# A four-layer hybrid decoder on eight cores: layer-norm statistics with per-partition operands, scan states copied by ScalarE, an output block moved, and the last merge done tile by tile

## What was changed

- `stats`: three immediate tensor-scalar forms on POOL (negated mean, mean square, mean) replace two; the square and the subtraction become one tensor-scalar with two operands per partition, and the last product becomes a tensor-scalar with one. Six instructions remain six; four dependent steps remain where there were five.
- The copies of the scan states leave DVE's `chain` and become `keep_state` on ACT: for chunk c it runs in step c + 1, after `scale_block` and before the wait for `d_p`; for the last chunk it runs in j = 0, after the tanh. ACT waits for the scan there, and for its own copies (`a_hc`) before it overwrites `tx`.
- ACT evicts `xc` before it copies the convolution state, not after; DVE waits for the new `a_xc`.
- In odd halves (tiles of 384 columns) the eighth block goes into c = 7 rather than j = 0, and PE makes g1 and g2 of j = 0 and 1 before yr of j = 0.
- In half 7 the last merge step (j = 7) runs tile by tile: PE makes yr and yc of a tile in turn, DVE merges each tile, and an output block waits for the tiles that hold its columns.

```diff
-    if h == 0:
+    if late_block(h) is None:
         for kinds in (("g1", "g2"), ("yr", "yc")):
             out += [(k, j, t) for j in range(2) for k in kinds for t in T]
         first = 2
     for j in range(first, NCH):
         out += [("g1", j, t) for t in T] + [("g2", j, t) for t in T]
+        if by_tile(h, j):
+            out += [(k, j, t) for t in T for k in ("yr", "yc")]
+            continue
...
+def by_tile(h, j):
+    return h == NH - 1 and j == NCH - 1
...
-    return first_block(h) + c if c < n - 1 else None
+    return first_block(h) + c if c < min(n, NCH) else None
...
 def late_block(h):
-    return None if h == 0 else first_block(h) + NB[(h - 1) % 2] - 1
+    return last_block(h) if h > 0 and NB[(h - 1) % 2] > NCH else None
...
-                    e.wait_ge(d_m, 8 * src + 8)
+                    e.wait_ge(d_m, 8 * src + 8 + (col // TN[1] if src == NH - 1 else 0))
...
+            def keep_state(s):
+                h, c = s // 8, s % 8
+                e.wait_ge(d_sc, s + 1)
+                if h % 2 == 0:
+                    e.activation(out=sout[:, c, 6:22], in_=s8(tx[:, 896:1024])[:, :, 7], func=AF.Identity)
+                    e.activation(out=hcar[:, c:c + 1], in_=tx[:, 895:896], func=AF.Identity).then_inc(a_hc, 1)
+                else:
+                    e.activation(out=sout[:, c, 0:1], in_=tx[:, WID[1] - 1:WID[1]],
+                                 func=AF.Identity).then_inc(a_hc, 1)
...
-                            e.activation(out=sout[:, c, 22:70].rearrange("p (s k) -> p s k", k=3),
-                                         in_=s8(flat(n)[:, 896:1024])[:, :, 5:8], func=AF.Identity,
-                                         bias=par(l, 0, c)).then_inc(a_c4, 1)
                             e.activation(out=xc[:, 0:896], in_=flat(n)[:, 0:896], func=AF.Identity, bias=bb,
                                          scale=w3)
                             e.activation(out=s11(xc[:, 899:1075])[:, :, 0:8], in_=s8(flat(n)[:, 896:1024]),
-                                         func=AF.Identity, bias=bb, scale=w3).then_inc(ev["xr"], 1)
+                                         func=AF.Identity, bias=bb, scale=w3).then_inc(a_xc, 1)
+                            e.activation(out=sout[:, c, 22:70].rearrange("p (s k) -> p s k", k=3),
+                                         in_=s8(flat(n)[:, 896:1024])[:, :, 5:8], func=AF.Identity,
+                                         bias=par(l, 0, c)).then_inc(ev["xr"], 1)
...
                     scale_block(normed_at(h, c))
+                    if c > 0:
+                        keep_state(s - 1)
                     if s > 0:
+                        e.wait_ge(a_hc, s)
                         e.wait_ge(d_p, s)
...
+                    if j == 0:
+                        keep_state(8 * h + 7)
                     if j < 2:
                         sumsq(normed_at(h, 8 + j))
                         scale_block(normed_at(h, 8 + j))
...
                 e.wait_ge(d_sc, s + 1)
-                if not odd:
-                    if c == 0 and l > 0:
-                        e.wait_ge(s_so, 16 * l)
-                    e.tensor_copy(out=hcar[:, c:c + 1], in_=tx[:, 895:896])
-                    e.tensor_copy(out=sout[:, c, 6:22], in_=s8(tx[:, 896:1024])[:, :, 7])
-                else:
-                    e.tensor_copy(out=sout[:, c, 0:1], in_=tx[:, W - 1:W])
...
+                    if by_tile(h, j):
+                        for t in range(NT[odd]):
+                            v = slice(t * N, (t + 1) * N)
+                            for kind, buf in (("yr", b1), ("yc", b2)):
+                                n = GI[(h, kind, j, t)]
+                                e.wait_ge(full, n + 1)
+                                e.scalar_tensor_tensor(out=buf[:, v], in0=buf[:, v], scalar=1.0,
+                                                       in1=ps[:, n % 8, 0:N], op0=ALU.add,
+                                                       op1=ALU.mult).then_inc(ev[kind], 1)
+                            e.wait_ge(ev["yc"], EV[(h, "yc", j, t)])
+                            e.tensor_tensor(out=mb[:, j, v], in0=b1[:, v], in1=b2[:, v],
+                                            op=ALU.add).then_inc(d_m, 1)
+                        continue
...
+                after(e.tensor_scalar(out=st[:, 4:5], in0=st[:, 0:1], scalar1=1.0 / D, scalar2=0.0, op0=ALU.mult,
+                                      op1=ALU.add))
                 ordered()
-                after(e.tensor_tensor(out=st[:, 4:5], in0=st[:, 2:3], in1=st[:, 2:3], op=ALU.mult))
-                ordered()
-                after(e.tensor_tensor(out=st[:, 5:6], in0=st[:, 3:4], in1=st[:, 4:5], op=ALU.subtract))
+                after(e.tensor_scalar(out=st[:, 5:6], in0=st[:, 2:3], scalar1=st[:, 4:5], scalar2=st[:, 3:4],
+                                      op0=ALU.mult, op1=ALU.add))
                 ordered()
                 after(e.tensor_tensor(out=st[:, 6:7], in0=st[:, 5:6], in1=mhalf[:], op=ALU.pow))
                 ordered()
-                e.tensor_tensor(out=st[:, 7:8], in0=st[:, 2:3], in1=st[:, 6:7], op=ALU.mult).then_inc(g_st, 1)
+                e.tensor_scalar(out=st[:, 7:8], in0=st[:, 6:7], scalar1=st[:, 2:3], scalar2=0.0,
+                                op0=ALU.mult, op1=ALU.add).then_inc(g_st, 1)
```

More of the change, by code:

```diff
@@ L78, in block_at, with last_block @@
     n = NB[(h - 1) % 2]
-    return first_block(h) + c if c < n - 1 else None
+    return first_block(h) + c if c < min(n, NCH) else None
+def last_block(h):
+    return first_block(h) + NB[(h - 1) % 2] - 1
 def late_block(h):
-    return None if h == 0 else first_block(h) + NB[(h - 1) % 2] - 1
+    return last_block(h) if h > 0 and NB[(h - 1) % 2] > NCH else None
 def normed_at(h, i):
@@ L111, in runs @@
     nt = 2 if kind == "o" else NT[h % 2]
-    if kind in ("ga", "gx"):
+    if kind in ("ga", "gx") or kind in ("yr", "yc") and by_tile(h, c):
         return [(GI[(h, kind, c, t)], 1, t) for t in range(nt)]
@@ L222, in build_nc @@
         a_mu = sem("mult_ready")
-        a_c4 = sem("conv4_state")
+        a_xc = sem("conv4_tap3")
         a_lq = sem("sumsq_ready")
         a_ln = sem("scaled_block")
+        a_hc = sem("states_copied")
         d_par = sem("derived_dve")
@@ L357, in prog_pe @@
                 elif h >= 2:
-                    last = late_block(h - 1)
+                    last = last_block(h - 1)
                     for i in (last - 1, last):
@@ L453, in prog_act @@
                         if odd:
-                            if t0 + m == 3:
+                            ins = e.activation(out=cols(xc, t0, m, N), in_=banks(n, m, N), func=AF.Identity,
+                                               bias=bb, scale=w3)
+                            if t0 + m < 3:
+                                ins.then_inc(ev["xr"], 1)
+                            else:
+                                ins.then_inc(a_xc, 1)
                                 e.activation(out=sout[:, c, 1:4], in_=ps[:, (n + m - 1) % 8, N - 3:N],
-                                             func=AF.Identity, bias=par(l, 0, c)).then_inc(a_c4, 1)
-                            e.activation(out=cols(xc, t0, m, N), in_=banks(n, m, N), func=AF.Identity, bias=bb,
-                                         scale=w3).then_inc(ev["xr"], 1)
-                        else:
-                            e.activation(out=sout[:, c, 22:70].rearrange("p (s k) -> p s k", k=3),
-                                         in_=s8(flat(n)[:, 896:1024])[:, :, 5:8], func=AF.Identity,
-                                         bias=par(l, 0, c)).then_inc(a_c4, 1)
+                                             func=AF.Identity, bias=par(l, 0, c)).then_inc(ev["xr"], 1)
+                        else:
                             e.activation(out=xc[:, 0:896], in_=flat(n)[:, 0:896], func=AF.Identity, bias=bb,
@@ L609, in chain @@
                 else:
+                    e.wait_ge(a_hc, s - 7)
                     e.tensor_tensor_scan(out=tx[:, 0:W], data0=av[:, 0:W], data1=tx[:, 0:W],
@@ L631, in prog_dve @@
                     e.wait_ge(a_xr, s + 1)
-                    e.wait_ge(ev["xr"], EV[(h, "xr", c, NT[odd] - 1)])
+                    e.wait_ge(a_xc, s + 1)
                     e.wait_ge(g_h4, s + 1)
@@ L723, in prog_dve @@
                         cast_block(normed_at(h, 7 + j))
+                    if by_tile(h, j):
+                        e.wait_ge(ev["g2"], EV[(h, "g2", j, NT[odd] - 1)])
+                        e.wait_ge(ev["g1"], EV[(h, "g1", j, NT[odd] - 1)])
+                        for t in range(NT[odd]):
[10 more added lines that the diff above has]
+                        continue
                     for kind, gk, buf in (("yr", "g1", b1), ("yc", "g2", b2)):
@@ L732, in prog_dve @@
                     if j == 0 and h > 0:
-                        e.wait_ge(full, full_at(h, "o", late_block(h)))
+                        e.wait_ge(full, full_at(h, "o", last_block(h)))
```

(6 more changed lines are left out.)

4 lines of the change are left out of this document (2 added, 2 removed).

## What the kernel has to compute

```python
def _layer(x, ...):                                  # 4 layers, D = 1024
    z = x @ w_in + b_in
    xr, gr, cb, cc, ch, gc, g_rnn, g_conv = split(z)
    xr_c = causal_dwconv4(xr) + conv4_b
    r, i = sigmoid(xr_c @ w_rg_a + b), sigmoid(xr_c @ w_rg_x + b)   # 8 diagonal blocks
    a = exp(-8 * r * softplus(-lam));  b = sqrt(1 - a*a) * i * xr_c
    hs = scan(h = a_t * h + b_t)                     # last h is an output (state)
    y_rnn  = (hs * silu(gr)) @ w_rnn_out
    v      = causal_dwconv3(cc * ch)
    y_conv = (cb * v * silu(gc)) @ w_conv_out
    m   = sigmoid(g_rnn) * y_rnn + sigmoid(g_conv) * y_conv
    x   = layernorm(ALPHA * x + m @ w_out)
```

## Where the time went without the edit

| | us |
|---|---|
| median of three runs | 2732.22 |
| the profiled execution, its own time | 2732.26 |
| its span, slowest core | 2730.5 |
| span of the other cores | 2726.1 to 2729.9 |
| busy in the span: PE | 2664.8 (98%) |
| DVE | 1685.4 (62%) |
| ACT | 1348.4 (49%) |
| POOL | 1010.3 (37%) |
| mean granted clock of PE, as a share of full speed | 0.997 |

### Profiler output for the unedited kernel

One profiled execution on the slowest core, in us unless ns is written; L12 is line 12 of the kernel. 1 busy time (PEld: TensorE's weight loads), 2 busy tenths in 40 slices (PEclk: granted clock), 3 DMA queues, 4 the chain that ended last, 5 costly groups with the idle time before them and its releaser, 6 DMA issues.

```text
span 2730.5 us, 41430 instructions; the slowest of 8 cores (2726.1 to 2730.5 us)
## 1 busy us (share of the span) xinstructions
PE 2664.8 (98%) x14208; PEld 1386.1 (51%) x14208; DVE 1685.4 (62%) x1575; ACT 1348.4 (49%) x1561; POOL 1010.3 (37%) x1239
## 2 busy tenths in 40 slices
PE   7999999999999999999999999999999999999997
PEld 2444455555444455556544445555654444555563
DVE  4773378833788248873388725886348862578525
ACT  4662276721667136762267514665136651566413
POOL 2220046510465306541055522553116651255303
PEclk9999999999999999999999999999999999999998
DMA  9846345682467945676246792656626679254552
GB/s 163 132 69 106 61 70 101 104 142 47 77 109 123 172 71 86 108 114 125 47 85 113 118 181 40 108 105 109 119 39 103 110 133 168 39 94 90 98 105 85
DMA packets 125625, 277.85 MB, mean 102 GB/s; under 512 B 61808, under 2 KB 61808, under 8 KB 124912
## 3 DMA queue, kind: packets, MB, share of 16 engines
q0 software_dynamic: 50112, 182.74, 44.9%
q1 hardware_dynamic: 75312, 92.47, 13.3%
HBM read 407.19 MB, written 37.32 MB: 163 GB/s over the span
## 4 chain that ended last, share of the span: by engine, by line
PE 81%; DVE 7%; ACT 5%; issue 5%; DMA 1%; POOL 1%; DVEq 0%; ACTq 0%; POOLq 0%
PE ps L324 73%; PE ps L350 7%; DVE xc L635 2%; PE ps L337 2%; DVE tx L607 1%; DMA xb_a<-xch 1%; ACT L508 1%; ACT av L508 1%; DVE ub L664 1%; DVE tx L600 1%; ACT ta L510 1%; ACT xr L439 1%; ACT xc L463 1%; DVE pb L622 1%; ACT sgc L496 0%
## 5 line engine op out<-in xcount | busy, mean ns | idle before, releaser
L324 PE MATMUL ps<-xb_b,wring 128*128 128x384 bf16 x6144 | 1019.1, 326 | 1.2 <-DVE ub L660 1.2
L324 PE MATMUL ps<-xb_a,wring 128*128 128x512 bf16 x4096 | 908.2, 380 | 34.8 <-DVE ub L671 16.2
L324 PEld LDWEIGHTS ps<-xb_b,wring 128*128 128x128 bf16 x6144 | 599.0, 98 | 404.0 <-issue 5.7
L324 PEld LDWEIGHTS ps<-xb_a,wring 128*128 128x128 bf16 x4096 | 399.1, 98 | 527.7 <-issue 55.5
L635 DVE SCALAR_TENSOR_TENSOR xc<-xr,parT,xc 128x1072 f32<-128x1072 bf16 (+1 forms) x192 | 264.3, 1376 | 250.6 <-ACT xc L465 118.8
L785 POOL DMA_DIRECT2D wring<-wall x319 | 183.2, 582 | 486.6 <-PE ps L324 442.9
L350 PE MATMUL ps<-wo,mb 128*128 128x512 bf16 x1088 | 246.3, 381 | 3.2 <-DVE mb L734 3.2
L823 POOL TENSOR_SCALAR stat<-stat 128x1 f32<-128x1 f32 x68 | 28.5, 419 | 591.9 <-ACT xo L415 591.9
L324 PE MATMUL ps<-pb,wring 128*128 128x384 bf16 (+1 forms) x1280 | 245.8, 347 | 0.7 <-issue 0.7
L324 PE MATMUL ps<-qb,wring 128*128 128x384 bf16 (+1 forms) x1280 | 245.8, 347 | 0.0
L500 ACT ACTIVATE ta<-ps,der 128x384 f32<-128x384 f32 (+1 forms) x160 | 100.1, 626 | 217.3 <-DVE pb L622 140.5
(11 more groups left out here) (129 smaller groups left out, 2989.7 us busy)
## 6 DMA issues: line engine op xcount, KB each, us to landing
wring<-wall POOLq DMA_DIRECT2D x319, 512.0 KB, 11.9
xres<-xblk SPq DMA_DIRECT2D x51, 512.0 KB, 3.9
xblk<-xres SPq DMA_DIRECT2D x47, 512.0 KB, 9.1
xblk<-xtok SPq DMA_DIRECT2D x17, 512.0 KB, 8.5
wo<-wout POOLq DMA_DIRECT2D x16, 512.0 KB, 23.4
y<-xblk SPq DMA_DIRECT2D x13, 512.0 KB, 3.9
gbt<-gb SPq DMA_DIRECT2D x4, 1024.0 KB, 39.7
xb_b<-xch POOLq DMA_DIRECT2D x3, 768.0 KB, 22.6
```

The costliest lines, as they stand in the source:

```text
L324: ins = e.matmul(ps[:, n % 8, 0:N], wring[:, un % NSLOT, half, k, :], src[:, t, k, :] if src is xb[h % 2] else src[:, k, t * N:(t + 1) * N ...
```

## A guess before measuring

PE's stream was taken as the bound nearly everywhere, so only its idle time could return: 4.0 + 2.4 + 6.5 + 4.8 = 17.7 us off 2732.26 gave 2714.6. Range 2706 to 2722, the forecast's own 2711 to 2718.

## Measured

New time over old: 0.9913, so faster.

| | us |
|---|---|
| kernel before, beside the changed one: median | 2731.77 (2731.01 to 2733.07) |
| changed kernel: median of four runs | 2707.69 (2707.44 to 2708.1) |
| ratio, 95% interval | 0.9913, 0.9902 to 0.9925 |
| profiled execution of the changed kernel, its span | 2707.74, 2706.2 |
| spans of its other cores | 2703.8 to 2706.1 |

The account below looks back on a forecast made before the run.

Parts of the forecast that it names:

- rival A: Even halves: POOL does not hold `pb`, so they lose 12.2 us instead of 4.0; time 2706.4, chance 0.15.
- I take the copies' worth here as 0: Even halves 2, 4, 6: removing DVE's copies gains 0, as `pb` then waits for POOL's L843 instead.
- The order of evictions, 0.19 a chunk: Even halves: evicting `xc` first starts DVE's taps and scan 0.19 us earlier, 4.0 us over 21 waits; also counted in half 0.
- the loop of the forecast: Even halves, one chunk long: `pb`, ACT's tanh to xr eviction, DVE's taps and scan, `pb` again; PE waits on `ub`, about 0.58.
- Statistics. I count 0: POOL's statistics, all halves: per-partition forms cost near 0.2 us like the others, waiting dominates, ACT and PE have cover; gain 0.
- rival C: POOL's per-partition form is costly and exceeds PE's 2.0 us of cover in even halves; slower, 2744, chance 0.06.
- Odd halves: 6.5 us: Last chunk of odd halves: the moved block removes PE's waits, 5.3 us on `xcb` and 1.2 on `ub`; bounds 0 to 6.5.
- The margin of the moved block: Odd halves, c = 7: with the block ahead, PE reaches the gates some 2.2 us after `xcb` is done.
- rival B: Odd halves: the wait only moves to yr, behind ACT's copy, `sumsq` and scaling; 6.5 us come back, 2721.1, chance 0.14.
- Half 0, 2.4: Half 0, without output blocks: `pb` takes the copy's place, with evictions 0.34 us for each of 7 chunks, 2.4 us.
- the end, 4.8: After the last merge: tile-by-tile work removes PE's 3.2 us wait on `mb` and 1.6 us of fallen clock; bounds 3.2 to 4.8.
- its signs: What would show the forecast right, among others: waits on `ub` of about 0.24 in half 0 and 0.4 in half 2.

Follow-up runs that it names:

- x3: The changed kernel with the copies of the scan states back on DVE behind the scan; 2712.9 us, ratio 0.993 to the kernel before.
- x7: The changed kernel with POOL waiting for `d_p` ahead of its gain and bias products in halves 2, 4 and 6; 2703.9 us, ratio 0.9896.
- x4: The changed kernel with ACT's old eviction order, the convolution state copied ahead of `xc`; 2717.1 us, ratio 0.9944 to the kernel before.
- x1: The changed kernel with POOL's statistics in their old two-tensor forms; 2708.5 us, ratio 0.9925 to the kernel before.
- x6: The changed kernel with the eighth output block of each odd half placed back in the merge; 2725.0 us, ratio 0.9974.
- x9: The changed kernel with old statistics everywhere and POOL waiting for `pb`, before its affine product (even halves) and its cast (odd halves); 2701.5 us, ratio 0.9869.
- x8: The changed kernel with old statistics in even halves, new in odd, and POOL waiting for `pb` before its affine product in even halves; 2700.9 us.

## Looking back

### Why the prediction was right, and where not

The time fell inside the range and 6.9 us below the forecast. That the range holds it is partly luck: 2707.7 lies outside the forecast's own 2711 to 2718 and 1.3 from rival A's 2706.4, for which the range had been drawn wider, and A's mechanism didn't come. By its steps:

- **"I take the copies' worth here as 0"**, since `pb` waits for L843: nearly so, 0.08 in most chunks and 3.2 us in the three even halves (`x3`). Rival A is out: `pb` took 3.38, not 1.2. `x7` shows the price of that order: 3.8 us, got back by one wait of POOL.
- **The order of evictions, 0.19 a chunk**: 0.26 (`x4`), and not by the loop of the forecast: in even halves it is the gates' wait for `xcb` that grows, by 5.7 us over the 21 chunks. That wait came with the new statistics (next point), so what the order is worth there with the old ones is not tested.
- **"Statistics. I count 0": the step that failed.** The net is 0 (`x1`), but by a loss of 4.8 in even halves and a gain of 4.2 in odd ones, and that these cancel is luck. The bound had asked what an instruction costs where nothing is in the way; there the new form takes 0.34 at least, 1.43 in the middle and 2.70 at most (L872), as it too waits for DVE's two-input instructions. POOL's place relative to DVE shifted, and the places, not the durations, made the time. The even halves' cover of 2.0 us (rival C) is used up: the last piece of `xcb` starts after the scan and ends with it, and in all 21 later chunks of core 7 the gates start only 0.25 to 0.40 after that piece. They start 7.06 to 7.22 behind the start of the projections ahead of them, against 6.91 in the kernel before and in `x1`: 4.3 us in all, which the list of waits doesn't show. That is rival C's mechanism at a small part of its price of 29 us. With the old statistics the even halves gave 7.7, with the new ones 2.9 in place of 4.0.
- **"Odd halves: 6.5 us": the mechanism was right, the term too small by 6.9.** It had only the last chunk's listed waits. The statistics' 4.2 belong here, by way of `pb` ahead of the cast. The rest, 13.4 - 4.2 = 9.2, is the moved block, some 7.4, with 1.8 us of shorter chunks: the first six distances of half 1 sum to 168.2 before and to 167.7 in `x1`, and the other three halves lose 0.4 to 0.6. The listed waits were not all the loss there: 0.26 a chunk stood in no list. The forecast cited `pb`'s 2.10 us to prove the hold, and did not ask what the hold cost in the odd halves themselves.
- **The margin of the moved block**: forecast 2.2 us for the gates behind `xcb`; the changed kernel's timeline of the last chunk, core 7: in half 1 it is 0.7 (526.77 - 526.08, rows below). No PE wait on g1's bank or on weights at yr: rival B is out.

```profile
524.94 1.14 POOL L935 CAST xcb<-xc 128x1152 bf16<-128x1152 f32 x1
...
526.77 0.81 PE L351 MATMUL ps<-xcb,wab 128*128 128x384 bf16 x4
```

- **Half 0, 2.4; the end, 4.8**: 2.55 and 4.9; the clock's share was 1.6 and is 1.69. In half 0 the gain comes off two waits (core 7): that on `ub` goes from 3.9 to 2.9 us, with the copies (`x3`), and that on the last piece of `xcb` from 4.5 to 2.7, with the evictions (`x4`). The forecast had not read the second, so its signs were off: `ub` is 0.42 a chunk there and not 0.24, and 0.29 in half 2 and not 0.4.

The Trainium skill's rule (page SBUF — State Buffer, section Who interferes with whom), that whichever of VectorE's two-input instruction and GpSimd's reading one issued first keeps the shared port to its end, is borne out here both ways round: `pb` 1.23 where it is first and 3.38 behind POOL's product; the scan 2.62, and 3.45 behind the cast.

The parts don't add up. Taken out one at a time they lose 0.8 us (statistics), 5.2 (copies), 9.4 (evictions), 17.3 (block) and 5.4 (last merge), 38 together, where the whole gained 24.1: each moves POOL's place for the others, and the block covers what the statistics cost.

### What to carry to other kernels

Where two engines shut each other out, another form of an instruction on one of them is not a cost to be summed but a shift in who comes first; lay the two timelines side by side in each kind of stage, and where the order matters, make it a wait: here two waits on POOL, with the old statistics, gave some 10 us more than the changed kernel has (`x9`'s profiled execution against 2707.74; its median of 2701.5 is 6 below, beside a kernel before that took 6 us longer there). And a list of waits doesn't hold all idle time: compare the period of a repeated group with what its matmuls need.

### What was not expected of the hardware

- A statistic of one element per partition that takes 0.34 us at the least took 2.70 in odd halves, and the power behind it 2.87 (L872, L875): the first began beside a tap of DVE and ended only behind the product that followed it, the second ran through the whole scan.
- 2.8 us without a matmul brought the granted clock down in two halves out of four of the same kernel and core (`x6`), and 3.24 us in seven cores of eight before the kernel's last 144 matmuls (the kernel before). What tells the cases apart stays open.
- In most odd chunks of `x8` the cast came ahead of the scan, by 0.10 us in the one shown, without an edit in that stage. The third step of the statistics took 0.18 for 1.40 there, from the same start beside the same tap of DVE; why is open.
